# Four weight-residual subtractions moved from VectorE to GpSimd, and their ScalarE copies moved ahead, in a hybrid encoder block

## The chip, the core and the metric

The kernel runs on one core of one Trainium2 chip. The metric is the device time of one execution in microseconds (us). Before the change the median of three runs is 932.62 us (930.16 to 932.91).

## The reference, cut to what matters

The block takes 512 tokens of width 1024 and computes one layer in fp32. Its first part is one wide projection and what uses it:

```
proj = h @ w_in  -> [q | k | v | z | xBC | dt | gate logits (2 x D)]
branch A: sliding-window attention, 8 heads, 2 kv heads, window 128, ALiBi, sinks
branch B: Mamba-2 SSD: conv + silu of xBC, chunked scan, times silu(z), gated RMSNorm
mix = (sig(gA) * (yA @ w_out_attn) + sig(gS) * (yS @ w_out_ssd)) @ w_out
h1 = LN1(alpha * h + mix);  out = LN2(alpha * h1 + HierMoE(h1) + ple gate)
```

What the change touches is the projection. The kernel multiplies with TensorE's rounded fp32 type (fp32r), and to keep precision it splits each operand in two rounded parts: w = w_hi + w_lo and h = h_hi + h_lo. A product is then three matmuls: w_hi h_hi, w_hi h_lo and w_lo h_hi.

## The kernel before, in words

The columns of w_in that feed the projection come in 20 pieces of 256 columns (seq 0 to 19): 0 to 4 are xBC, 5 is k and v, 6 and 7 are q, 8 to 11 are z, 12 to 19 are the gates. A piece is 128 x 2048 fp32, 1 MB. It passes through four steps:

1. SyncE's queue loads it into ring slot seq % 4 (line 544). The load of piece seq waits until the piece that had the slot four places earlier has been used: for piece 10 until the second q tile is projected (semaphore pe_q at 2), for 11 until the fourth (pe_q at 4), for 12 until two z tiles are (pe_z at 2), for 13 until four are (pe_z at 4).
2. ScalarE rounds it into another slot: `part(seq)`, which waits for the load, then copies (an instruction CAST at line 1094) and raises w_hi.
3. GpSimd computes w_lo = w - w_hi in place: `rest(seq)`, one TENSOR_TENSOR of 128 x 2048 at line 668, behind w_hi, and raises w_lo. For pieces 10 to 13 it is VectorE that does this, in two halves of 128 x 1024 each: `rest_half`, line 1518.
4. TensorE (line 736) waits for w_lo and projects.

Each engine works through its own instructions in the written order, so a wait of one instruction holds all that stand behind it on that engine.

The stretch at issue lies between the q projections and the SSD part, about 125 to 210 us. It is a loop over n = 0 to 7, which interleaves attention with the z projection; each n is one half of the heads of one token tile of 128 (n = 0 and 1 have one key tile, the others two).

- TensorE: z projection of n (two groups of 24 matmuls of 256 columns, line 736), scores of n + 1 (line 794), attend(n - 1), which multiplies the probabilities with v (line 825), then `probs_t(n)`, the transposes of the probabilities (line 812), which wait for prob_ready.
- VectorE: `softmax_in(n)` (lines 1483 to 1490: scores plus bias, maximum, sink), then, when ScalarE has the exponentials, `softmax_out(n)` (lines 1499 to 1501: sum, reciprocal, multiply, which raises prob_ready), then `silu_z(n)` (line 1507), then for n above 0 one `rest_half`.
- ScalarE: `softmax_exp(n)` (lines 1187 and 1189), `z_tanh(n)` (line 1179), attn_out(n - 1) and probs_out(n) (copies out of PSUM, line 1094), then for even n one `part`: piece 10 behind n = 0, 11 behind n = 2, 12 behind n = 4, 13 behind n = 6.

Ahead of the loop ScalarE copies k, v and the four q tiles out of PSUM, and behind the second q tile computes the exponential of dt (lines 1169 and 1171), on which a chain of small VectorE operations waits (lines 1458 to 1468), which stands before `softmax_in(0)` on VectorE. GpSimd has no instruction between rest(9) and rest(14).

Of the kernel before, what the change touches and what calls it, by code (L numbers as in the profile page):

```python
# [17 lines left out]
ALU = mybir.AluOpType  # L18
ACT = mybir.ActivationFunctionType
F32 = mybir.dt.float32  # L20
# [70 lines left out]
PROJ = 20  # L91
HI_OF = [(4, 5, 8, 9, 10, 11)[seq % 6] if seq < 12 else 4 + seq % 2 for seq in range(PROJ)]
H_SLOT = 6
SLOT_OF = [seq % 4 for seq in range(PROJ)] + [*range(10)]
GATE_SLOT = 8
DVE_RESTS = (10, 14)


def uses():
# [121 lines left out]
def block_kernel(nc, aps, out):  # L221
    with ExitStack() as ctx:
        def sem(name):
            return ctx.enter_context(nc.semaphore(name))
# [21 lines left out]
        def shaped(base, pattern, rounded=False, **k):  # L246
            n = 1
            for v in k.values():
                n *= v
            if rounded:  # L250
                words = ring_r[:, base:base + n] if base < RING else arena_r[:, base - RING:base - RING + n]
            else:
                words = at(base, n)
            return words.rearrange(pattern, **k)
# [8 lines left out]
        ring = shaped(R_RING, "p (s k n) -> p s k n", s=SLOTS, k=KD, n=256)  # L263
# [193 lines left out]
        s_w_hi = sem("w_hi")  # L457
        s_w_lo = sem("w_lo")
# [33 lines left out]
        def bank(key, n=512, banks=1):  # L492
            b = plan[key][0]
            flat = psum[:, b:b + banks, :].rearrange("p b n -> p (b n)")
            return flat[:, 0:n]
# [13 lines left out]
        def arrived(eng, seq):  # L509
            eng.wait_ge(slot_in[SLOT_OF[seq]], 16 * landings(SLOT_OF[seq], seq))  # L510

        def w_parts(seq):

            return ring_parts[:, HI_OF[seq]], ring_parts[:, SLOT_OF[seq]]

        def z_part(n):

            i, c = 2 * (n % 2), 256 * (n // 2)
            return sz[:, i:i + 2, c:c + 256]
# [95 lines left out]
        def _(pool):  # L615
# [48 lines left out]
            def rest(seq):  # L664

                hi, lo = w_parts(seq)
                pool.wait_ge(s_w_hi, seq + 1)
                g.tensor_tensor(lo, ring[:, SLOT_OF[seq]], hi.bitcast(F32), ALU.subtract).then_inc(s_w_lo, 1)  # L668
# [8 lines left out]
            pool.wait_ge(s_pe_hT, 2 * NT)  # L677
            for i in range(NT):
                g.tensor_scalar(h[:, i, :], h[:, i, :], ALPHA, None, ALU.mult).then_inc(s_ah_ready, 1)
            for seq in range(8, DVE_RESTS[0]):  # L680
                rest(seq)
            pool.wait_ge(s_w_lo, DVE_RESTS[1])
            for seq in range(DVE_RESTS[1], PROJ):
                rest(seq)
            pool.wait_ge(s_pe_yT, NT)
            for dst, name, landed in ((A1w, "ln1_w", s_ln1_in), (A1b, "ln1_b", s_ln1_in), (bple, "b_ple_gate", s_bple_in)):
# [403 lines left out]
        def _(act):  # L1090
            A = nc.scalar.activation

            def copy(dst, src):
                return nc.scalar.copy(dst, src)  # L1094
# [32 lines left out]
            def part(seq):  # L1127

                arrived(act, seq)
                if seq >= 6:  # L1130
                    name, value = USED[seq - 6 if seq < 14 else seq - 2]
                    act.wait_ge(sems[name], value)
                copy(w_parts(seq)[0], ring[:, SLOT_OF[seq]]).then_inc(s_w_hi, 1)
# [29 lines left out]
            for j in range(4):  # L1163
                act.wait_ge(s_pe_q, j + 1)
                copy(qT[:, j, :], bank(("q", j))).then_inc(s_q_read, 1)
                if j == 1:

                    act.wait_ge(s_dt_exp_in, 1)
                    A(dta.rearrange("p i n -> p (i n)"), dta.rearrange("p i n -> p (i n)"), ACT.Exp)\
                        .then_inc(s_dt_exp, 1)  # L1170
                    A(a_row, a_row, ACT.Exp).then_inc(s_dt_exp, 1)
# [3 lines left out]
            def z_tanh(n):  # L1175
                act.wait_ge(s_pe_z, n + 1)
                if n == 0:
                    act.wait_ge(s_silu_done, NX)
                A(z_part(n), bank(("z", n)).rearrange("p (i n) -> p i n", i=2), ACT.Tanh, scale=0.5)\
                    .then_inc(s_tz_done, 1)  # L1180

            def softmax_exp(n):
                w = 256 if n >= 2 else P
                act.wait_ge(s_nmax_ready, n + 1)
                a = att[:, n % 2]
                for m in range(4):
                    A(prob[:, m, 0:w], prob[:, m, 0:w], ACT.Exp, bias=a[:, 1, m:m + 1],
                      accum_out=a[:, 3, m:m + 1])
                A(a[:, 2, :], a[:, 2, :], ACT.Exp).then_inc(s_exp_done, 1)

            def probs_out(n):
                act.wait_ge(s_pe_pt, n + 1)
                if n:
                    act.wait_ge(s_pe_av, n)
                w = 2 if n >= 2 else 1
                copy(probT[:, :, 0:w, :], bank(("pt", n), D, 2).rearrange("p (m w t) -> p m w t", m=4, w=2)[:, :, 0:w, :])\
                    .then_inc(s_pt_read, 1)

            def attn_out(n):
                i, hf = divmod(n, 2)  # L1200
                act.wait_ge(s_pe_av, n + 1)
                if n == 0:
                    act.wait_ge(s_zeroed, 16 * ZERO_DMAS)
                copy(yaT[:, 2 * hf:2 * hf + 2, i * P:(i + 1) * P], bank(("av", n), 256).rearrange("p (j t) -> p j t", j=2))\
                    .then_inc(s_av_read, 1)

            for n in range(8):
                softmax_exp(n)
                z_tanh(n)
                if n:  # L1210
                    attn_out(n - 1)
                probs_out(n)
                if n % 2 == 0:
                    part(DVE_RESTS[0] + n // 2)
            attn_out(7)

            def gate_tanh(g):
# [114 lines left out]
        def _(dve):  # L1332
            v = nc.vector
# [140 lines left out]
            def softmax_in(n):  # L1474
                i, hf = divmod(n, 2)
                w = 256 if i else P
                a = att[:, n % 2]
                dve.wait_ge(s_pe_sc, n + 1)
                if n:
                    dve.wait_ge(s_pe_pt, n)  # L1480
                o = bank(("sc", n), D, 2).rearrange("p (m w) -> p m w", m=4)[:, :, 0:w]
                pr = prob[:, :, 0:w]
                v.scalar_tensor_tensor(pr, o, HD ** -0.5, bias[:, 4 * hf:4 * hf + 4, 256 - w:256], ALU.mult, ALU.add)\
                    .then_inc(s_sc_read, 1)
                dve.wait_ge(s_sc_read, seen(s_sc_read))
                link(v.tensor_reduce(a[:, 0, :], pr, AX.X, ALU.max))
                two = lambda r: a[:, r, :].rearrange("p (g j) -> p g j", g=2)
                link(v.tensor_tensor(two(0), two(0), sink_v[:, :, hf, :], ALU.max))
                link(v.tensor_tensor(two(2), sink_v[:, :, hf, :], two(0), ALU.subtract))
                v.tensor_scalar(a[:, 1, :], a[:, 0, :], -1.0, None, ALU.mult)\  # L1490
                    .then_inc(s_nmax_ready, 1)
                dve.wait_ge(s_nmax_ready, seen(s_nmax_ready))

            def softmax_out(n):
                w = 256 if n >= 2 else P
                a = att[:, n % 2]
                pr = prob[:, :, 0:w]
                dve.wait_ge(s_exp_done, n + 1)
                link(v.tensor_tensor(a[:, 4, :], a[:, 2, :], a[:, 3, :], ALU.add))
                link(v.reciprocal(a[:, 5, :], a[:, 4, :]))  # L1500
                v.tensor_tensor(pr, pr, a[:, 5, :].unsqueeze(2).broadcast_to([P, 4, w]), ALU.mult)\
                    .then_inc(s_prob_ready, 1)
                dve.wait_ge(s_prob_ready, seen(s_prob_ready))

            def silu_z(n):
                dve.wait_ge(s_tz_done, n + 1)
                v.scalar_tensor_tensor(z_part(n), z_part(n), 1.0, bank(("z", n)).rearrange("p (i n) -> p i n", i=2),
                                       ALU.add, ALU.mult).then_inc(s_z_read, 1)
                dve.wait_ge(s_z_read, seen(s_z_read))

            def rest_half(seq, part):

                hi, lo = w_parts(seq)
                ks = slice(4 * part, 4 * part + 4)
                if part == 0:
                    dve.wait_ge(s_w_lo, seq)
                    dve.wait_ge(s_w_hi, seq + 1)
                ins = v.tensor_tensor(lo[:, ks], ring[:, SLOT_OF[seq], ks], hi[:, ks].bitcast(F32), ALU.subtract)
                if part == 1:
                    ins.then_inc(s_w_lo, 1)  # L1520

            for n in range(8):
                softmax_in(n)
                softmax_out(n)
                silu_z(n)
                if n:
                    rest_half(DVE_RESTS[0] + (n - 1) // 2, (n - 1) % 2)
            rest_half(DVE_RESTS[1] - 1, 1)

            heads = lambda t: t.rearrange("p (h e) -> p h e", e=SP)  # L1530
            per_head = lambda r, n=16: r.unsqueeze(2).broadcast_to([r.shape[0], n, SP])
# [353 lines left out]
```

## Time and profile before

| what | value |
|---|---|
| median of three runs | 932.62 us |
| the profiled execution's own time | 932.91 us |
| its span | 931.2 us |
| TensorE (PE) busy | 836.2 us, 90% |
| VectorE (DVE) busy | 427.1 us, 46% |
| ScalarE (ACT) busy | 177.2 us, 19% |
| GpSimd (POOL) busy | 135.2 us, 15% |
| chain of work that ended last | PE 87%, DVE 7%, DMA 2% |

The span is the time between the first and the last recorded instruction; the execution's own time is 1.7 us longer. Busy shares are averages over stages with different limits. PE is the matmuls of TensorE, PEld its weight loads, SP the SyncE queue that issues loads. L736 is line 736 of the kernel. A value in brackets behind a row is how long the engine sat idle before it and whose work ended the idle time. The profile shows each instruction's start and duration, and "x8" that eight instructions in a row are merged in one line.

### The profile page before, as it was taken

Reading aid. Unit: us, or ns where it says so; the run is one execution under the profiler, and the core shown is the slowest. Engines: PE = TensorE matmul, PEld = TensorE weight load, DVE = VectorE, ACT = ScalarE, POOL = GpSimd, SP = SyncE. Lnnn points to the kernel's source line nnn. Section 1 sums busy time; section 2 is a strip of 40 time slices with the busy share of each in tenths; the row PEclk is TensorE's granted clock in tenths of the full one; section 3 lists DMA queues with packets and bytes.
Section 4 is the critical chain, followed back from the end, with each engine's and each line's share of the span. In section 5 each row is a group of like instructions: output and inputs, shape, how many; then the busy total and the mean of one; then the engine's idle time right before and its main releaser. Section 6 shows DMA issues by size and latency. Waiting matters only on the chain.

```text
span 931.2 us, 11302 instructions
## 1 busy us (share of the span) xinstructions
PE 836.2 (90%) x4489; PEld 580.3 (62%) x4489; DVE 427.1 (46%) x788; ACT 177.2 (19%) x331; POOL 135.2 (15%) x70
## 2 busy tenths in 40 slices
PE   0499999999999999999999998999999999999900
PEld 0388789988888884444449887565655565565500
DVE  5999525676888862121547732121112211121137
ACT  4222225553223210000001010111111111111122
POOL 6734740000312300000005000000000000000042
PEclk9999999999999999999999999999999999999965
DMA  9524132121112217121009190569999999999352
GB/s 304 204 90 92 52 102 74 47 90 39 55 48 66 68 63 298 45 91 45 1 11 351 46 315 2 181 207 358 360 364 364 357 361 363 363 358 361 130 195 99
DMA packets 119296, 163.42 MB, mean 176 GB/s; under 512 B 14412, under 2 KB 102614, under 8 KB 118742
## 3 DMA queue, kind: packets, MB, share of 16 engines
q1 hardware_dynamic: 113184, 139.68, 45.7%
q0 software_dynamic: 3072, 12.63, 3.8%
q10 hardware_dynamic: 2998, 10.53, 2.8%
q8 instruction: 29, 0.48, 0.2%
q14 instruction: 13, 0.11, 0.0%
HBM read 148.15 MB, written 14.68 MB: 175 GB/s over the span
## 4 chain that ended last, share of the span: by engine, by line
PE 87%; DVE 7%; DMA 2%; issue 2%; ACT 1%; POOL 1%; ACTq 0%; SPq 0%; DVEq 0%; POOLq 0%
PE psum L736 25%; PE psum L1014 14%; PE psum L1026 12%; PE psum L1041 6%; PE psum L945 6%; PE psum L935 6%; PE psum L984 4%; PE psum L926 3%; DVE arena L1380 2%; PE psum L875 2%; DVE arena L1379 2%; PE psum L895 1%; ACT arena L1094 1%; PE psum L986 1%; PE psum L825 1%
## 5 line engine op out<-in xcount | busy, mean ns | idle before, releaser
L736 PE MATMUL psum<-ring_r 128*128 128x512 f32 (+1 forms) x768 | 210.1, 358 | 2.6 <-DVE arena L1565 1.3
L736 PEld LDWEIGHTS psum<-ring_r 128*128 128x128 f32 x768 | 136.8, 190 | 26.1 <-issue 2.4
L1014 PEld LDWEIGHTS psum<-arena 128*128 128x128 f32 x1088 | 125.5, 194 | 28.4 <-issue 25.2
L1014 PE MATMUL psum<-arena 128*128 128x128 f32 x1088 | 131.6, 280 | 2.9 <-DVE arena L1718 2.9
L1094 ACT COPY arena<-psum 128x512 f32<-128x512 f32 (+3 forms) x104 | 58.6, 583 | 354.2 <-PE psum L952 139.8
L1026 PE MATMUL psum<-ring,arena 128*64 128x512 f32 x512 | 113.4, 595 | 7.9 <-ACT arena L1094 7.9
L668 POOL TENSOR_TENSOR ring_r<-ring,ring_r 128x2048 fp32r<-128x2048 f32 x16 | 75.2, 4703 | 206.6 <-ACT ring_r L1094 206.6
L736 PE MATMUL psum<-arena_r,ring_r 128*128 128x512 f32 x256 | 100.5, 392 | 0.0
L1813 DVE SCALAR_TENSOR_TENSOR arena<-arena,psum 128x256 f32<-128x256 f32 x16 | 6.7, 422 | 186.5 <-ACT arena L1270 186.5
L1026 PEld LDWEIGHTS psum<-ring,arena 128*64 128x64 f32 x512 | 37.1, 137 | 73.9 <-issue 65.5
L699 POOL DMA_INDIRECT ring<-y_rows,rowsU x8 | 10.1, 1265 | 389.4 <-ACT arena L1094 387.2
L1041 PE MATMUL psum<-ring,arena 128*64 128x512 f32 x256 | 58.5, 598 | 0.9 <-issue 0.9
L984 PE MATMUL psum<-arena 128*128 128x256 f32 x256 | 58.1, 380 | 0.3 <-DVE arena L1718 0.3
L945 PE MATMUL psum<-ring,arena 128*128 128x512 f32 x128 | 55.2, 593 | 1.6 <-DVE arena L1648 1.6
L935 PE MATMUL psum<-arena,ring 128*128 128x512 f32 x128 | 55.1, 592 | 0.0
L736 PEld LDWEIGHTS psum<-arena_r,ring_r 128*128 128x128 f32 x256 | 48.5, 190 | 9.7
L984 PEld LDWEIGHTS psum<-arena 128*128 128x128 f32 x256 | 48.4, 190 | 7.1 <-issue 0.7
L945 PEld LDWEIGHTS psum<-ring,arena 128*128 128x128 f32 x128 | 24.2, 190 | 32.5 <-issue 30.1
L935 PEld LDWEIGHTS psum<-arena,ring 128*128 128x128 f32 x128 | 24.3, 190 | 30.6 <-issue 30.6
L1822 DVE COPY arena<-psum 128x512 f32<-128x512 f32 x16 | 11.1, 692 | 69.0 <-PE psum L1041 69.0
L736 PE MATMUL psum<-ring_r,arena_r 128*128 128x256 f32 (+1 forms) x144 | 41.3, 295 | 0.0
L1094 ACT CAST ring_r<-ring 128x2048 fp32r<-128x2048 f32 x20 | 37.9, 1897 | 4.5 <-DMA ring<-in_w_in_dram 4.4
(241 smaller groups left out, 873.3 us busy)
## 6 DMA issues: line engine op xcount, KB each, us to landing
ring<-in_w_exp_gate_dram SPq DMA_DIRECT2D x32, 1024.0 KB, 12.2
ring<-in_w_exp_up_dram SPq DMA_DIRECT2D x32, 1024.0 KB, 12.5
ring<-in_w_exp_down_dram SPq DMA_DIRECT2D x32, 1024.0 KB, 9.1
ring<-in_w_in_dram SPq DMA_DIRECT2D x18, 1024.0 KB, 5.2
y_rows<-arena ACTq DMA_DIRECT2D x16, 512.0 KB, 7.6
y_rows<-arena POOLq DMA_DIRECT2D x4, 1024.0 KB, 7.3
ring<-in_w_out_ssd_dram SPq DMA_DIRECT2D x4, 1024.0 KB, 8.1
ring<-in_w_out_dram SPq DMA_DIRECT2D x4, 1024.0 KB, 10.6
```

What stands on the lines that cost most here:

```text
L668: g.tensor_tensor(lo, ring[:, SLOT_OF[seq]], hi.bitcast(F32), ALU.subtract).then_inc(s_w_lo, 1)
L736: t = mm(o, a, b, start=(first and j == 0), stop=(last and j == 2))
L875: t = mm(o[:, m * P:(m + 1) * P], dta[:, c, hh:hh + 1].broadcast_to([P, P]), upper, start=True, stop=True)
L926: t = mm(o, ringN[:, s, j % 2, n * P:(n + 1) * P], yaT[:, j, :], start=(j == 0), stop=(j == 3))
L935: t = mm(o, ringN[:, s, k % 2, n * P:(n + 1) * P], yT[:, :, k, :], start=(k == 0), stop=(k == KD - 1))
L945: t = mm(o, mixT[:, k, i * P:(i + 1) * P], ringN[:, s, k % 2, b * 512:(b + 1) * 512], start=(k == 0), stop=(k == KD - 1))
L984: mm(o[:, 0:PS], hT[:, k, i * P:(i + 1) * P], pgw[s % 2][:, k, :], start=(k == 0), stop=(k == KD - 1))
L1014: t = mm(o[:, k, :], h[:, i, c:c + P], onehot[:, buf, i, :], start=(i == 0), stop=(i == NT - 1))
L1026: t = mm(psum[sides[half], u % 2, :], xgT[:, buf, k, sides[half]], ring[:, s:s + 2, k, :], start=(k == 0), stop=(k == KD - 1))
L1041: t = mm(psum[sides[half], 4 + b, :], eactT[:, u % 2, k, sides[half]], ringN[:, s, k, b * 512:(b + 1) * 512], start=(k == 0), stop=(k == 1))
L1094: return nc.scalar.copy(dst, src)
L1379: link(v.scalar_tensor_tensor(x[:, i, :], x[:, i, :], mva[:, i, 0:1], w, ALU.subtract, ALU.mult))
```

## The change

VectorE's `rest_half` is deleted, with its eight calls. GpSimd does `rest(seq)` for 8 to 19 without a break. ScalarE's `part` moves ahead: piece 10 now stands behind the copy of the second q tile (and ahead of the exponentials of dt), 11 behind the copy of the fourth (and ahead of the copy of v and of `softmax_exp(0)`), 12 behind `z_tanh(1)`, 13 behind `z_tanh(3)`, both ahead of the two copies of their n. Loads, slots and what each `part` waits for are as before.

```
-DVE_RESTS = (10, 14)
...
             for i in range(NT):
                 g.tensor_scalar(h[:, i, :], h[:, i, :], ALPHA, None, ALU.mult).then_inc(s_ah_ready, 1)
-            for seq in range(8, DVE_RESTS[0]):
-                rest(seq)
-            pool.wait_ge(s_w_lo, DVE_RESTS[1])
-            for seq in range(DVE_RESTS[1], PROJ):
+            for seq in range(8, PROJ):
                 rest(seq)
...
                 act.wait_ge(s_pe_q, j + 1)
                 copy(qT[:, j, :], bank(("q", j))).then_inc(s_q_read, 1)
+                if j % 2:
+                    part(10 + j // 2)
...
                 A(z_part(n), bank(("z", n)).rearrange("p (i n) -> p i n", i=2), ACT.Tanh, scale=0.5)\
                     .then_inc(s_tz_done, 1)
+                if n in (1, 3):
+                    part(12 + n // 2)
...
                 probs_out(n)
-                if n % 2 == 0:
-                    part(DVE_RESTS[0] + n // 2)
             attn_out(7)
...
-            def rest_half(seq, part):
-
-                hi, lo = w_parts(seq)
-                ks = slice(4 * part, 4 * part + 4)
-                if part == 0:
-                    dve.wait_ge(s_w_lo, seq)
-                    dve.wait_ge(s_w_hi, seq + 1)
-                ins = v.tensor_tensor(lo[:, ks], ring[:, SLOT_OF[seq], ks], hi[:, ks].bitcast(F32), ALU.subtract)
-                if part == 1:
-                    ins.then_inc(s_w_lo, 1)
-
             for n in range(8):
                 softmax_in(n)
                 softmax_out(n)
                 silu_z(n)
-                if n:
-                    rest_half(DVE_RESTS[0] + (n - 1) // 2, (n - 1) % 2)
-            rest_half(DVE_RESTS[1] - 1, 1)
```

## Rows read from the trace of the kernel before

**Rows 1.** Busy time by engine, 145 to 210 us; then PEclk, DMA share, GB/s.
```profile
145.00:210.00 65.00, 63.87 (x550) 59.19 (x550) 44.85 (x72) 35.72 (x89) 0.00 (x0) 1.00 0.21 66
```

**Rows 2.** Groups by line, 137 to 210 us: busy us, mean ns, idle before.
```profile
L1518 DVE TENSOR_TENSOR ring_r<-ring,ring_r 128x1024 fp32r<-128x1024 f32 x8 | 9.7, 1224 | 0.2
```

**Rows 3.** Timeline of TensorE's matmuls: start us, duration us, instruction.
```profile
144.86 0.66 PE L812 MATMUL psum<-arena 128*128 128x128 f32 x4
...
151.19 1.14 PE L794 MATMUL psum<-arena 64*128 64x256 f32 x8
...
160.94 1.09 PE L812 MATMUL psum<-arena 128*128 128x128 f32 x8
...
167.71 1.14 PE L794 MATMUL psum<-arena 64*128 64x256 f32 x8
...
179.64 1.09 PE L812 MATMUL psum<-arena 128*128 128x128 f32 x8
```

**Rows 4.** Timeline of ScalarE, 119 to 160 us.
```profile
119.64 1.92 ACT L1094 CAST ring_r<-ring 128x2048 fp32r<-128x2048 f32 x1 [4.45 <-DMA ring<-in_w_in_dram]
...
125.49 0.58 ACT L1094 COPY arena<-psum 128x512 f32<-128x512 f32 x1 [3.45 <-PE psum L736]
...
136.94 1.07 ACT L1094 COPY arena<-psum 128x512 f32<-128x512 f32 x2 [4.86 <-PE psum L736]
140.50 0.40 ACT L1187 ACTIVATE arena<-arena 128x128 f32<-128x128 f32 x1 [2.48 <-DVE arena L1490]
...
156.97 0.51 ACT L1187 ACTIVATE arena<-arena 128x256 f32<-128x256 f32 x1 [2.84 <-DVE arena L1490]
...
158.96 0.19 ACT L1189 ACTIVATE arena<-arena 128x4 f32<-128x4 f32 x1
```

**Rows 5.** Timeline of VectorE, 126 to 161 us.
```profile
126.93 0.20 DVE L1458 TENSOR_SCALAR arena<-arena 128x64 f32<-128x64 f32 x1 [0.50 <-ACT arena L1171]
...
138.45 0.69 DVE L1483 SCALAR_TENSOR_TENSOR arena<-psum,arena 128x512 f32<-128x512 f32 x1 [7.17 <-PE psum L794]
...
142.36 0.17 DVE L1499 TENSOR_TENSOR arena<-arena 128x4 f32<-128x4 f32 x1 [1.89 <-ACT arena L1189]
...
142.77 0.69 DVE L1501 TENSOR_TENSOR arena<-arena 128x512 f32<-128x512 f32 x1
...
159.66 1.23 DVE L1501 TENSOR_TENSOR arena<-arena 128x1024 f32<-128x1024 f32 x1
```

**Rows 6.** Timelines of GpSimd and VectorE at two rests of GpSimd.
```profile
42.72 4.56 POOL L668 TENSOR_TENSOR ring_r<-ring,ring_r 128x2048 fp32r<-128x2048 f32 x1 [5.20 <-ACT ring_r L1094]
...
42.94 4.50 DVE L1409 TENSOR_TENSOR arena_r<-arena,arena_r 128x128 fp32r<-128x128 f32 x1 [1.00 <-ACT arena_r L1094]
...
245.38 4.54 POOL L668 TENSOR_TENSOR ring_r<-ring,ring_r 128x2048 fp32r<-128x2048 f32 x1 [9.21 <-ACT ring_r L1094]
...
248.10 2.90 DVE L1555 TENSOR_TENSOR arena<-arena 128x1024 f32<-128x1024 f32 x1
```

**Rows 7.** DMA issues, 100 to 215, 125 to 126, 136 to 138 us: KB, us to landing.
```profile
ring<-in_w_in_dram SPq DMA_DIRECT2D x7, 1024.0 KB, 5.1
...
ring<-in_w_in_dram SPq DMA_DIRECT2D x1, 1024.0 KB, 4.9
...
ring<-in_w_in_dram SPq DMA_DIRECT2D x1, 1024.0 KB, 6.6
```

**Rows 8.** TensorE's last matmuls, three pairs of line 736, and one window as in rows 1.
```profile
882.95 3.65 PE L1041 MATMUL psum<-ring,arena 128*64 128x512 f32 x16 [0.89 <-issue]
...
892.00:893.00 1.00, 0.00 (x0) 0.00 (x0) 0.00 (x0) 0.19 (x1) 0.00 (x0) 0.50 0.00 0
...
42.64 1.05 PE L736 MATMUL psum<-ring_r 128*128 128x512 f32 x2
...
45.20 0.76 PE L736 MATMUL psum<-ring_r 128*128 128x512 f32 x2
...
120.30 0.62 PE L736 MATMUL psum<-ring_r 128*128 128x512 f32 x2
```

## The prediction, on record before the changed kernel ran

> **What bounds the kernel now.** I read the chain of waits first: it runs through TensorE almost throughout, so the question for each edit is whether TensorE comes to wait. In the stretch that the change touches, the busy times by window show TensorE's matmuls at 63.87 of 65 us from 145 to 210 us, at full granted clock, with VectorE at 44.85 and ScalarE at 35.72 [rows 1]. The stage is TensorE's, with 1.1 us of idle time in it. So what leaves VectorE here buys nothing by itself: the eight halves that go are 9.7 us of VectorE [rows 2], all beside matmuls. The most that could be won is the idle 1.1 us.
>
> What matters is how near each `probs_t(n)` runs to its probabilities. For n = 0, TensorE starts the transposes at 144.86 [rows 3]; the probabilities were ready at 142.77 + 0.69 = 143.46 [rows 5], 1.4 us of slack. For n = 2, TensorE starts at 160.94 [rows 3] and the probabilities come at 159.66 + 1.23 = 160.89 [rows 5]: no slack. A delay of ScalarE or VectorE of a microsecond or two at an even n therefore shows in the time.
>
> **Part by part: the early casts.** A cast is 1.9 us wherever it stands [rows 4]. What is new is its wait. In the old place, behind `probs_out` of n = 0, 2, 4, 6, piece 10 had landed long before. In the new place each `part` comes up on ScalarE at the moment that its load is issued: the load of piece 10 waits for the second q tile and so does the copy in front of `part(10)`; piece 11 with the fourth q tile, 12 with z tile 1, 13 with z tile 3. ScalarE then stands through the whole load. Piece 9 shows it already now: idle 4.45 us, released by the DMA [rows 4]. Seven loads of this size around here land in 5.1 us in the median, those of pieces 10 and 11 in 4.9 and 6.6 [rows 7]. I take 5.5, between the median and the longest, since several of the four lie above the median; 4.9 and 6.6 are the ends for the range. Queued behind the waiting casts are the exponentials of dt (10), the copy of v and `softmax_exp(0)` (11), and attn_out, probs_out and `softmax_exp(n + 1)` (12 and 13). SP's queue and its order are untouched; loads only follow TensorE.
>
> **Part by part: the rests on GpSimd.** One is 4.56 us [rows 6] instead of two halves of 1.22 [rows 2]. No projection waits for it: piece 10 has its w_lo at about 138, and is used near 170. Its price is elsewhere. While GpSimd subtracts, VectorE instructions that read two operands in SBUF don't run: the one of 128 x 128 at 42.94 took 4.50 us and ended at 47.44, just after GpSimd's (42.72 + 4.56 = 47.28), and the one of 128 x 1024 at 248.10 took 2.90 and ended at 251.00, 1.08 after GpSimd's 249.92 [rows 6]. It stands until GpSimd is done, then takes its own time. All of `softmax_out` is of this kind but the reciprocal (lines 1499 and 1501). Rests follow their casts at once, and the casts now stand just ahead of `softmax_exp`, so each rest 11, 12, 13 is under way when `softmax_out` is due. Before, GpSimd was idle in this stage. The bounds of this cost: nothing, if short operations slip past and the long one too; or the remainder of GpSimd's instruction, about 2.4, 1.6 and 1.2 us below. I take the whole remainder, as both rows do.
>
> The Trainium skill bears on how short an operation may be and still be held: "SBUF — State Buffer", section "Who interferes with whom", says that a VectorE instruction with two SBUF inputs contends with a GpSimd instruction that reads SBUF, and that whoever comes second is blocked for the whole instruction of the other. The trace's shortest case is 128 x 128; the first held one here is 128 x 4. If that one and the reciprocal slipped past, each of the three stalls would be 0.4 us shorter, and the sum 10.1 in place of the one below.
>
> **The sum, along the clock of the profile.** The second q tile is copied at 125.49 [rows 4]. Load 10 lands at 131.0, cast to 132.9, rest 10 on GpSimd to 137.5. The dt chain (some 4.4 us from 126.93 [rows 5]) begins 6 us later, is held by rest 10 and ends near 141; `softmax_in(0)`, due at 138.45 [rows 5], comes 2.7 us late and has its result at 143.1. That costs nothing, because ScalarE can't use it: it is in the next wait, and if that cover were gone the 2.7 less the slack of 1.4 would show.
>
> *Stall at n = 0.* Fourth q tile at 136.9 [rows 4], load 11 at 142.4, cast to 144.3, copy of v to 144.8, exponentials (140.50 to the next VectorE step at 142.36, 1.75 of work [rows 4, 5]) to 146.5. GpSimd subtracts from 144.35 to 148.95, so the `softmax_out` of 1.1 [rows 5] ends at 150.05. TensorE, there at 144.8, waits 5.3 us (2.9 without GpSimd).
>
> *Stall at n = 2.* z tile 1 is done at 151.19 + 5.3 = 156.5 [rows 3]. Load 12 at 162.0, cast to 163.95, two copies (the wider 0.58, as at 125.49 [rows 4]; 0.8 to 0.9 together) to 164.8, exponentials (156.97 to 159.15 [rows 4], 2.15) to 166.95. GpSimd to 168.6, `softmax_out` of 1.65 [rows 5] to 170.25. TensorE is there at 160.94 + 5.3 = 166.2 and waits 4.1.
>
> *Stall at n = 4.* z tile 3 at 167.71 + 9.4 = 177.1 [rows 3]. Load 13 at 182.6, cast to 184.5, copies (0.4 and 1.0) to 185.85, exponentials to 188.0, GpSimd to 189.2, `softmax_out` to 190.85. TensorE is there at 179.64 + 9.4 = 189.05 [rows 3] and waits 1.85. At odd n the probabilities come before TensorE as now, since `part` stands behind their `softmax_exp`, and from n = 5 nothing is added.
>
> Sum: 5.3 + 4.1 + 1.85 = 11.3 us, and nothing further on gives it back, as pieces 14 to 19 and all that follows hang on TensorE's own progress. Against the profiled execution (932.91) this is 944.2; that one lies 0.3 above the median, so against the median I forecast 944.0. With every load at 4.9 the same steps give 9.5, with every load at 6.6 they give 14.6.
>
> **Rivals.**
> (a) GpSimd doesn't hold VectorE in `softmax_out`. Then only the waits for loads are left: 3.0 + 2.5 + 0.8 = 6.3 us, 939. Against it are both pairs of [rows 6]; for it, that no row has an operation of four elements.
> (b) The stalls come as forecast and TensorE's clock falls in them. The last matmuls end at 886.6 and the granted clock is 0.50 (1.2 GHz) from 892 on [rows 8], so an idle time of about 5.4 us was enough there; the first stall is 5.3. What it would cost: behind the idle stretches of the start the pair of matmuls at 42.64 took 1.05 us, the one at 45.20 took 0.76, and one at 120.30 takes 0.62 [rows 8]. So at least 3 us, by an estimate 4, go at about half the pace, which costs 2 us for one fall and 4 for two: 946 to 948. The Trainium skill says in "TensorE: Matmul & The Clock Gate", Part 1, that idle time brings the lower clock and only sustained work ends it; by that the first stall could well be long enough, and this rival holds.
> (c) Not slower. VectorE sets the pace of the stage: at n = 2 the probabilities come 0.05 us before TensorE, and without the halves VectorE reaches each `softmax_in` earlier. It would win what TensorE idles now, 1.1 us [rows 1]: 931.5, which can't be told from no change. It decides if ScalarE's wait for a load is under about 1 us, so that it fits in the 1.4 us of slack. Against it: the waits would have to be 3 to 4 us shorter than the 4.45 that piece 9 has [rows 4].
> (d) The change doesn't do what it says, because ScalarE's wait is absorbed elsewhere (the load in fact issued earlier than the tile's end): a partial cost, 934 to 938.
>
> **How the numbers follow.** A difference under 0.3% (2.8 us) can't be told from no change for this kernel. Chances: forecast 0.56, (b) 0.22, (a) 0.12, (d) 0.05, (c) 0.05. Slower by over 0.3% takes the first three and part of (d): 0.93; within 0.3% 0.05; faster by over 0.3% 0.02, as TensorE's idle time in the stage is less than that. The range runs from (a) with short loads, 938.5, to (b), 948.
>
> **What would show it.** In the changed kernel's timeline ScalarE should have four casts each with about 5 us of idle time before it, released by the DMA; GpSimd four rests of 4.6 near 133, 144, 164 and 185; VectorE's line 1499 at n = 0, 2 and 4 with durations of 1 to 2.5 us instead of 0.17; and TensorE three idle times ahead of line 812 of about 5.3, 4.1 and 1.9, released by line 1501, with none from n = 5. The granted clock between 140 and 180 tells (b). The dt chain should be late without anyone on TensorE waiting. Wrong would be: no idle time of TensorE at line 812, or casts that don't wait.

## The result, and the profile after

The changed kernel takes 948.64 us in the median of four runs (947.05 to 949.88), against 931.78 before. With three further runs of it (946.27 to 948.98) the ratio of the means is 1.0177, with a 95% interval of 1.0156 to 1.0198. By the medians it is slower by 16.9 us, where 11.3 were forecast, and lies 0.6 us above the range; that 0.6 is less than the spread of the runs, the 5.6 between 16.9 and 11.3 is not.

The profiled execution has a span of 947.1 us, 15.9 more than before. All of it arises between about 137 and 225 us. From the first score matmul of n = 0 to attend(7) TensorE needed 71.2 us before (137.63 to 208.82) and needs 87.8 now (137.44 to 225.20), 16.6 more; the parts ahead of it and behind it are 0.2 and 0.5 us shorter in this execution. TensorE's timeline in that stretch, with start us, duration us, instruction and the idle time ahead of it:

```profile
150.82 1.11 PE L808 MATMUL psum<-arena 128*128 128x128 f32 x4 [6.08 <-DVE arena L1499]
...
173.54 1.97 PE L808 MATMUL psum<-arena 128*128 128x128 f32 x8 [4.66 <-DVE arena L1499]
...
196.00 1.10 PE L808 MATMUL psum<-arena 128*128 128x128 f32 x8 [1.39 <-DVE arena L1499]
```

These are `probs_t(0)`, `probs_t(2)` and `probs_t(4)`; line numbers are up to 20 lower than in [rows 3]. They wait for VectorE's last operation of `softmax_out`, 12.1 us in all. Before, the same transposes had no idle time ahead of them. The odd n and those from 5 on have none now either.

Who holds VectorE? Three timelines of the same stretch, ScalarE's casts, GpSimd's rests and VectorE's first operation of `softmax_out`:

```profile
143.33 1.90 ACT L1090 CAST ring_r<-ring 128x2048 fp32r<-128x2048 f32 x1 [6.00 <-DMA ring<-in_w_in_dram]
...
165.50 1.91 ACT L1090 CAST ring_r<-ring 128x2048 fp32r<-128x2048 f32 x1 [5.89 <-DMA ring<-in_w_in_dram]
...
187.90 1.90 ACT L1090 CAST ring_r<-ring 128x2048 fp32r<-128x2048 f32 x1 [4.58 <-DMA ring<-in_w_in_dram]
...
145.31 4.50 POOL L667 TENSOR_TENSOR ring_r<-ring,ring_r 128x2048 fp32r<-128x2048 f32 x1 [8.26 <-ACT ring_r L1090]
167.49 4.50 POOL L667 TENSOR_TENSOR ring_r<-ring,ring_r 128x2048 fp32r<-128x2048 f32 x1 [17.68 <-ACT ring_r L1090]
189.88 4.57 POOL L667 TENSOR_TENSOR ring_r<-ring,ring_r 128x2048 fp32r<-128x2048 f32 x1 [17.89 <-ACT ring_r L1090]
...
147.46 2.37 DVE L1497 TENSOR_TENSOR arena<-arena 128x4 f32<-128x4 f32 x1 [4.14 <-ACT arena L1189]
...
170.33 1.68 DVE L1497 TENSOR_TENSOR arena<-arena 128x4 f32<-128x4 f32 x1 [5.89 <-ACT arena L1189]
...
193.16 1.32 DVE L1497 TENSOR_TENSOR arena<-arena 128x4 f32<-128x4 f32 x1 [3.65 <-ACT arena L1189]
```

Read them in threes: a cast, its rest, and the operation of VectorE that meets the rest. The first cast begins after 6.0 us of waiting for its load; its rest runs on GpSimd from 145.31 to 149.81; VectorE's operation, four numbers a partition, is ready to start at 147.46 and ends at 149.83. That same form took 0.17 us before [rows 5]. The second and third triple repeat it.

Stalls of 12.1 us leave 4.5 of the stage's 16.6 unexplained. They are in the granted clock, the third column from the end of the windows (window, its length, busy time of PE, PEld, DVE, ACT, POOL, clock, DMA share, GB/s), and in the pace of the projection right after a stall:

```profile
147.00:148.00 1.00, 0.00 (x0) 0.00 (x0) 0.54 (x1) 0.84 (x4) 1.00 (x1) 0.97 0.00 0
148.00:149.00 1.00, 0.00 (x0) 0.00 (x0) 1.00 (x1) 0.00 (x0) 1.00 (x1) 0.50 0.00 0
154.00:155.00 1.00, 1.00 (x8) 1.00 (x7) 0.09 (x1) 0.88 (x5) 0.00 (x0) 0.62 0.00 0
155.00:156.00 1.00, 1.00 (x11) 1.00 (x10) 0.03 (x1) 0.87 (x6) 0.00 (x0) 1.00 0.00 0
...
172.00:173.00 1.00, 0.00 (x0) 0.00 (x0) 0.93 (x3) 0.00 (x0) 0.00 (x0) 0.50 0.00 0
178.00:179.00 1.00, 1.00 (x8) 1.00 (x7) 0.62 (x4) 0.24 (x1) 0.00 (x0) 0.67 0.00 0
...
152.38 0.63 PE L732 MATMUL psum<-ring_r 128*128 128x256 f32 x2
...
154.87 0.40 PE L732 MATMUL psum<-ring_r 128*128 128x256 f32 x2
...
158.90 1.13 PE L790 MATMUL psum<-arena 64*128 64x256 f32 x8
...
182.62 1.13 PE L790 MATMUL psum<-arena 64*128 64x256 f32 x8
```

TensorE stopped at 144.75. The clock fell to 0.50 (1.2 GHz) at about 147.95, and came back at about 154.8 (the window 154 to 155 has 0.62, so 0.76 us of it at 0.50), 3.9 us after TensorE resumed at 150.82. In that time three matmuls of 256 columns came every 0.64 us instead of every 0.36. The second stall did the same: low until about 178.7, 5.1 us after the restart at 173.54. What that cost is read from the same work before and after. From `probs_t(0)` to the next scores TensorE takes 8.08 us (150.82 to 158.90) where it took 6.33 (144.86 to 151.19 in [rows 3]), and from `probs_t(2)` 9.08 (173.54 to 182.62) where it took 6.77 (160.94 to 167.71): 1.8 and 2.3 us, together 4.1. That all but closes the account: 12.1 + 4.1 = 16.2 of 16.6. The third stall, 1.4 us, has no fall.

The page of the changed kernel tells the same in its chain:

```profile
PE 83%; DVE 8%; DMA 4%; ACT 2%; issue 2%; POOL 0%; ACTq 0%; SPq 0%; DVEq 0%; POOLq 0%
```

DMA had 2% before. GpSimd stands at 0% although it holds VectorE: a held operation counts as VectorE's own time.

### The profile page after: what moved, and what is told of

Read it like the earlier page. It is cut to its first block, busy times and chain, and to the rows that moved or that the text cites. A ratio compares the mean times of both kernels' runs of the same rounds, so it can differ in the third digit from the quotient of the medians.

```text
span 947.1 us, 11294 instructions
## 1 busy us (share of the span) xinstructions
PE 840.8 (89%) x4489; PEld 584.5 (62%) x4489; DVE 426.3 (45%) x780; ACT 176.5 (19%) x331; POOL 151.3 (16%) x74
## 4 chain that ended last, share of the span: by engine, by line
PE 83%; DVE 8%; DMA 4%; ACT 2%; issue 2%; POOL 0%; ACTq 0%; SPq 0%; DVEq 0%; POOLq 0%
PE psum L732 23%; PE psum L1010 14%; PE psum L1022 12%; PE psum L1037 6%; PE psum L941 6%; PE psum L931 6%; PE psum L980 4%; PE psum L922 3%; DMA ring<-in_w_in_dram 2%; DVE arena L1378 2%; ACT arena L1090 2%; DVE arena L1377 2%; PE psum L871 2%; PE psum L891 1%; PE psum L982 1%
## 5 line engine op out<-in xcount | busy, mean ns | idle before, releaser
L732 PE MATMUL psum<-ring_r 128*128 128x512 f32 (+1 forms) x768 | 213.2, 363 | 2.6 <-DVE arena L1549 1.3
L732 PEld LDWEIGHTS psum<-ring_r 128*128 128x128 f32 x768 | 139.4, 194 | 26.1 <-issue 2.4
L667 POOL TENSOR_TENSOR ring_r<-ring,ring_r 128x2048 fp32r<-128x2048 f32 x20 | 93.4, 4670 | 205.3 <-ACT ring_r L1090 205.3
L695 POOL DMA_INDIRECT ring<-y_rows,rowsU x8 | 8.1, 1017 | 389.4 <-ACT arena L1090 387.2
## 6 DMA issues: line engine op xcount, KB each, us to landing
ring<-in_w_exp_gate_dram SPq DMA_DIRECT2D x32, 1024.0 KB, 12.1
```

The source lines that it names most:

```text
L732: t = mm(o, a, b, start=(first and j == 0), stop=(last and j == 2))
```

## The experiments

The theory after the result has three causes: (1) ScalarE waits for loads in front of `softmax_exp`, (2) GpSimd's rests hold VectorE in `softmax_out`, (3) TensorE's clock falls in the long stalls and the next projection runs slowly. The rivals each give one cause the whole.

**e1: only the casts go back.** ScalarE's `part` stands behind n = 0, 2, 4, 6 again.

```
-                if j % 2:
-                    part(10 + j // 2)
...
-                if n in (1, 3):
-                    part(12 + n // 2)
...
                 probs_out(n)
+                if n % 2 == 0:
+                    part(10 + n // 2)
```

> ScalarE's casts of pieces 10 to 13 stand behind n = 0, 2, 4, 6 again, as in the kernel before; their rests stay on GpSimd. Theory A (three causes: waits for loads on ScalarE, GpSimd holding VectorE, and TensorE's clock falling in the long stalls): no cast waits; GpSimd's four rests now meet softmax_out at the odd n, four stalls of TensorE of 0.7 to 2 us, together about 4.7, the clock stays at 1.00, so about 936.5. Rival B (the work on GpSimd is what costs): still about 948. Rival C (only the waits for loads cost): 931.8, as before.

Measured: 949.59 us, ratio 1.0191 (1.0174 to 1.0208). No wait for the loads of pieces 10 to 13 is left, and the kernel is no faster than the changed one. The size that I had given to the hold was wrong. VectorE's timeline of e1, then TensorE's, and a window behind its second stall:

```profile
148.66 2.94 DVE L1495 TENSOR_TENSOR arena<-arena 128x4 f32<-128x4 f32 x1 [1.93 <-ACT arena L1185]
...
165.05 4.49 DVE L1486 TENSOR_SCALAR arena<-arena 128x4 f32<-128x4 f32 x1
...
188.53 4.50 DVE L1486 TENSOR_SCALAR arena<-arena 128x4 f32<-128x4 f32 x1
...
173.54 0.66 PE L808 MATMUL psum<-arena 128*128 128x128 f32 x4 [3.21 <-DVE arena L1497]
...
197.02 1.09 PE L808 MATMUL psum<-arena 128*128 128x128 f32 x8 [3.21 <-DVE arena L1497]
...
220.50 1.75 PE L808 MATMUL psum<-arena 128*128 128x128 f32 x7 [4.28 <-DVE arena L1497]
...
174.00:175.00 1.00, 1.00 (x9) 1.00 (x8) 0.42 (x2) 0.32 (x1) 0.00 (x0) 0.74 0.00 0
```

GpSimd's rests ran from 164.93 and 188.42 here, 0.1 us ahead of the last operation of `softmax_in`, a TENSOR_SCALAR of four numbers with a single operand in SBUF. It was held to the end, 4.5 us, for 0.17 us of work. I had let `softmax_in` slip through just before the rest. So the four stalls (with one of 0.71 at n = 1) are 11.4 us instead of 4.7, and the clock fell three times, at n = 3 and 5 only 0.9 and 1.4 us after TensorE had resumed. The last time, ahead of the SSD part, it stayed low until about 229.1 us, 8.6 us after TensorE had resumed; from attend(7) to the end this execution takes 726.4 us instead of 722.4. GpSimd alone can cost as much as the whole change.

**e2: only the casts move, VectorE does the rests.** The kernel before, with its `rest_half`, and ScalarE's three edits of the change.

> The casts of pieces 10 to 13 stand early, as in the changed kernel, and VectorE does their rests in halves, as in the kernel before. Theory A: ScalarE waits 4.6 to 6 us for each load; stalls of 4.1 us at n = 0, 3.5 at n = 2, 0.5 at n = 4, together 8.1. If the first two still let the clock fall, 2 us come with each: 940 without a fall, 944 with two. Rival B (GpSimd is what costs): 932. Rival C (only the waits for loads): 948.

Measured: 945.40 us, ratio 1.0146 (1.0129 to 1.0163). A cast of this kernel and the first two stalls:

```profile
141.40 1.90 ACT L1094 CAST ring_r<-ring 128x2048 fp32r<-128x2048 f32 x1 [5.96 <-DMA ring<-in_w_in_dram]
...
146.69 1.12 PE L812 MATMUL psum<-arena 128*128 128x128 f32 x4 [3.85 <-DVE arena L1503]
...
166.95 1.97 PE L812 MATMUL psum<-arena 128*128 128x128 f32 x8 [2.91 <-DVE arena L1503]
...
167.00:168.00 1.00, 1.00 (x5) 1.00 (x6) 0.96 (x2) 0.00 (x0) 0.00 (x0) 0.50 0.00 0
```

Stalls of 7.3 us against 8.1 expected, and both let the clock fall, even the one of 2.9 us. The waits for loads by themselves make 13.4 us in the median. The profiled execution was the fastest of the five (940.3), and its stage is 10.2 us longer than before; the others lie at 944.4 to 945.9, with a mean granted clock of 0.969 against 0.972, so with more time at the lower clock. No trace shows where that lies.

**e3: the stalls filled.** The changed kernel, with matmuls that nobody reads in front of the wait of `probs_t(0)` and `probs_t(2)`.

```
+                if n in FILL:                      # FILL = {0: 44, 2: 30}
+                    pe.wait_ge(s_sc_read, 1)
+                    for f in range(FILL[n]):
+                        mm(psum[:, 5, 0:256], hT_hi[:, f % KD, 0:P], hT_hi[:, f % KD, 0:256], start=True, stop=True)
                 pe.wait_ge(s_prob_ready, n + 1)
```

> The changed kernel, with matmuls whose results nobody reads ahead of the wait for the probabilities: 44 of 256 columns at n = 0 and 30 at n = 2, about 5.2 and 3.5 us at full clock, so inside the stalls of 6.1 and 4.7. Theory A: the granted clock stays at 1.00, and the 1.8 and 2.4 us that the two slow stretches cost come back: about 944.5 although more work is done. Rival D (the clock falls as a companion of the stall and costs nothing, since TensorE waits anyway): 948.5, or more by what the added matmuls overrun.

Measured: 944.40 us, ratio 1.0133 (1.011 to 1.0156). Nothing of the causes of the stalls was touched and TensorE does 74 matmuls more, and it is 4.2 us faster than the changed kernel. In the windows the clock never leaves 1.00:

```profile
137.00:225.00 88.00, 84.08 (x717) 77.91 (x716) 48.11 (x90) 38.15 (x102) 14.43 (x4) 1.00 0.20 61
```

From the first score matmul to attend(7) it needs 83.1 us instead of 87.8. Some of these 4.7 us are luck: ScalarE waited 4.8 us for load 12 in this execution and 5.9 in the changed kernel's. The medians, 4.2 us apart, and the pair e2 and e6 below carry cause 3 and its price.

**e6: e2 with its stalls filled** (28 matmuls at n = 0, 18 at n = 2).

> The kernel with early casts and VectorE's rests, with matmuls whose results nobody reads ahead of the wait for the probabilities: 28 of 256 columns at n = 0, 18 at n = 2, inside the stalls of 3.9 and 2.9 us. Theory A: the clock no longer falls, and the 1.5 to 2 us of each slow stretch come back: 941.5 against 945.4 without them. Rival D (the fall costs nothing): 945.4 or more.

Measured: 941.51 us, ratio 1.0104 (1.0084 to 1.0123): 3.9 us less than e2. In its profile the clock stays at 1.00, and the stage is 8.2 us longer than before, which is 2.2 us of stalls, some 5.5 of added matmuls (46 at 0.12) and 0.5 open.

**e4: no wait for the loads.** The changed kernel without the loads of pieces 11 to 13. ScalarE casts numbers of h and GpSimd subtracts from h, so both keep their size; the outputs aren't those of the reference.

> The changed kernel without the loads of pieces 11, 12 and 13: ScalarE casts numbers of h in their place, and GpSimd subtracts from h, so the casts and rests keep their size and don't wait for a load. Theory A: of the waits only that of piece 10 is left. GpSimd's rests now meet softmax_in and softmax_out earlier, with stalls of 2 to 3 us at n = 0 and at n = 2, clock at 1.00: about 936 to 937.5. Rival B (GpSimd is what costs): 948. Rival C (only the waits for loads): 932.

Measured: 943.95 us, ratio 1.0134 (1.0117 to 1.0151), against 937.5 at the most. The stalls of TensorE are again larger than I had them:

```profile
149.76 0.47 PE L817 MATMUL psum<-arena 128*128 128x128 f32 x1 [6.04 <-DVE arena L1511]
...
169.63 1.10 PE L817 MATMUL psum<-arena 128*128 128x128 f32 x8 [1.90 <-DVE arena L1511]
...
137.53 6.13 DVE L1474 SCALAR_TENSOR_TENSOR arena<-arena 128x64 f32<-128x64 f32 x7
...
162.98 2.25 DVE L1498 TENSOR_TENSOR arena<-arena 128x4 f32<-128x4 f32 x1
...
178.97 4.61 POOL L676 TENSOR_TENSOR ring_r<-arena,ring_r 128x2048 fp32r<-128x2048 f32 x1 [13.76 <-ACT ring_r L1099]
...
180.21 1.23 DVE L1493 SCALAR_TENSOR_TENSOR arena<-psum,arena 128x1024 f32<-128x1024 f32 x1 [1.59 <-PE psum L817]
181.47 1.22 DVE L1496 TENSOR_REDUCE arena<-arena 128x4 f32<-128x1024 f32 x1
182.72 0.88 DVE L1498 TENSOR_TENSOR arena<-arena 128x4 f32<-128x4 f32 x1
```

The stall at n = 0 comes from the chain of dt. The rest of piece 10 holds its first operation, the rest of piece 11 (138.19 to 142.80) its seven SCALAR_TENSOR_TENSOR, which took 6.13 us in place of 1.78 in the changed kernel, so `softmax_in(0)` starts at 144.70 instead of 141.30. At n = 2 a TENSOR_TENSOR of four numbers in `softmax_in(2)` is held for 2.25 us. The last four rows tell what GpSimd holds and what not. Beside its rest of 178.97 to 183.58 the operation that reads one operand in PSUM and one in SBUF took its usual 1.23 us, and the maximum, with one operand in SBUF, its usual 1.22; the TENSOR_TENSOR behind them, with two in SBUF, stood until 183.60.

**e7: neither.** As e4, but with VectorE's rests: early casts, no loads of 11 to 13, nothing on GpSimd.

> The kernel with early casts and VectorE's rests, without the loads of pieces 11 to 13 (ScalarE casts numbers of h, VectorE subtracts from h). Both causes are gone but for the wait for load 10. Theory A: no stall at n = 0, 2, 4, clock at 1.00: 932. Rival E (the order itself, with a cast of 1.9 us ahead of softmax_exp and of the copies, costs something): 934 to 938.

Measured: 931.24 us, ratio 0.9998 (0.9988 to 1.0007), and no idle time of TensorE ahead of the transposes of the probabilities. The order on ScalarE costs nothing by itself. With the three others this makes a square, in medians:

| | rests on VectorE | rests on GpSimd |
|---|---|---|
| casts early, no wait for loads 11 to 13 | 931.2 (e7) | 944.0 (e4) |
| casts early, waits for the loads | 945.4 (e2) | 948.6 (the change) |

Against e7 the hold alone makes 12.7 us, the waits alone 14.2, both together 17.4. They don't add up. Part of that is in the timelines: both delay the same transposes, so what one makes TensorE wait, the other need not add. How much of the medians the clock makes isn't shown. The traced executions have two falls in the change, two in e2 and one in e4; those of e2 and e4 were the fastest of their kernels, with a stage 10.2 and 9.9 us longer than before, and the other runs of both have a lower mean clock (0.969 against 0.972 and 0.973).

**e5: piece 10 alone as in the change.**

> Only piece 10 as in the changed kernel: cast behind the second q tile, rest on GpSimd. Pieces 11 to 13 as before (casts behind n = 2, 4, 6, rests on VectorE). Theory A: ScalarE's wait for load 10 delays the chain of dt, GpSimd's rest holds that chain, softmax_in(0) ends 2.7 us later than before, and as nothing hides this now, 1.2 us beyond the slack show at n = 0: 933.2, no fall of the clock. Rival (the wait of piece 10 is covered whatever follows): 932.0. Rival (any cast that waits costs several us): 937 or more.

Measured in eleven runs: 934.99 us, ratio 1.0034 (1.002 to 1.0048). The prediction had called this part free as long as ScalarE waits for load 11. Without that cover it shows:

```profile
133.81 4.36 DVE L1458 TENSOR_SCALAR arena<-arena 128x64 f32<-128x64 f32 x1 [6.06 <-ACT arena L1171]
...
147.42 0.66 PE L812 MATMUL psum<-arena 128*128 128x128 f32 x4 [1.64 <-DVE arena L1501]
```

The chain of dt is held at its first operation, again a TENSOR_SCALAR, and TensorE waits 1.6 us. The profiled execution bears 1.6 us out; the median lies 3.3 above the kernel before, with runs from 932.3 to 938.6. What the remaining 1.7 is stays open; the slowest run has the lowest mean clock of them (0.971 against 0.974), so in some executions the clock may fall here too.

**e9: the rests in quarters.** GpSimd's instruction of 128 x 2048 is cut in four of 128 x 512, for pieces 10 to 13.

```
-                g.tensor_tensor(lo, ring[:, SLOT_OF[seq]], hi.bitcast(F32), ALU.subtract).then_inc(s_w_lo, 1)
+                step = 2 if 10 <= seq < 14 else KD
+                for k in range(0, KD, step):
+                    ks = slice(k, k + step)
+                    ins = g.tensor_tensor(lo[:, ks], ring[:, SLOT_OF[seq], ks], hi[:, ks].bitcast(F32), ALU.subtract)
+                ins.then_inc(s_w_lo, 1)
```

> The changed kernel, with GpSimd's rests of pieces 10 to 13 cut in four instructions of 128 x 512 each. Theory A with a hold for one instruction: VectorE gets in between two quarters, each held operation waits at most 1.2 us, the stalls at n = 0 and 2 shrink by 1 to 1.5 us each, though the loads' waits stay: 945 to 946.5. Rival F (GpSimd keeps the port over back-to-back instructions): 948.5, with VectorE's line 1497 held for 1.3 to 2.4 us as in the changed kernel.

Measured: 948.65 us, ratio 1.0175 (1.0156 to 1.0195), as the changed kernel. By the time the rival wins; by the timeline of VectorE the hold is for one instruction and VectorE does get in between:

```profile
148.78 0.36 DVE L1501 TENSOR_TENSOR arena<-arena 128x4 f32<-128x4 f32 x1 [5.20 <-ACT arena L1193]
149.17 0.18 DVE L1502 RECIPROCAL arena<-arena 128x4 f32<-128x4 f32 x1
149.39 1.50 DVE L1503 TENSOR_TENSOR arena<-arena 128x512 f32<-128x512 f32 x1
```

The small operation is held 0.2 us and the large one 0.8, with GpSimd busy from 146.63 to 152.02. The stall at n = 0 is 5.0 us instead of 6.1; at n = 2 VectorE was held twice and nothing was won. The clock came back later after the restarts in this execution (4.5 and 5.4 us instead of 3.9 and 5.1), which took some 0.4 of the 1.1 us back, so the stage is 0.6 us shorter (87.2 instead of 87.8). That is less than the runs of one kernel differ by. The mechanism is shown, a gain in the kernel's time is not.

**e8: the same hold, at the kernel's start.** The hold also explains a row at the start of the kernel before. Timelines of VectorE and TensorE before the change:

```profile
26.85 4.21 DVE L1379 SCALAR_TENSOR_TENSOR arena<-arena 128x1024 f32<-128x1024 f32 x1
31.09 5.40 DVE L1380 SCALAR_TENSOR_TENSOR arena<-arena 128x1024 f32<-128x1024 f32 x1
...
36.54 3.68 PE L726 MATMUL psum<-arena 128*128 128x128 f32 x16 [8.91 <-DVE arena L1380]
```

Two operations of 1.3 us are stretched to 4.2 and 5.4 by GpSimd's rests of pieces 0 and 1 (24.49 to 35.41), and all of TensorE waits. One line ahead of those rests:

```
+            pool.wait_ge(s_h_ready, NT - 1)
             for seq in range(2):
                 rest(seq)
```

> The kernel before (without the change), with one more wait: GpSimd's rests of pieces 0 and 1 begin only when VectorE has normalised the first three tiles of h. Before, they run from 24.5 to 35.4 us and VectorE's two last norm operations, 1.3 us each, take 4.2 and 5.4 beside them, with TensorE idle for 8.9 us until they end. Theory A (GpSimd holds VectorE): those two take 1.3 each, h is ready near 29.6 instead of 36.5, rest 0 ends near 34.2, and the first projection starts at 34.5 instead of 41.6: the kernel takes 924 to 926. Rival (the rests are needed so early that their delay costs what the norm wins): 931 to 933.

Measured: 925.70 us, ratio 0.9928 (0.9908 to 0.9948). The same operations in e8:

```profile
27.29 1.28 DVE L1380 SCALAR_TENSOR_TENSOR arena<-arena 128x1024 f32<-128x1024 f32 x1
28.60 1.28 DVE L1381 SCALAR_TENSOR_TENSOR arena<-arena 128x1024 f32<-128x1024 f32 x1
...
29.94 3.67 PE L727 MATMUL psum<-arena 128*128 128x128 f32 x16 [1.87 <-DVE arena L1381]
```

The transposes of the last two tiles start at 29.9 instead of 36.5. GpSimd's two rests, which took 10.9 us beside these operations, take 9.05 now. The hold isn't gone, it meets operations that matter less: a TENSOR_SCALAR of 128 x 66 takes 3.93 us from 35.14 (0.20 before), and a SCALAR_TENSOR_TENSOR of 128 x 256 takes 6.71 from 39.31 (0.41 before). A wait added on GpSimd makes the kernel 6.6 us faster than before the change.

**e10: and the idle 1.1 us at attend(7).** TensorE transposes x for the first SSD chunk ahead of attend(7).

> As e8, and TensorE transposes the first tiles of x for the SSD part ahead of attend(7) instead of behind it, so that it has work while ScalarE copies the last probabilities. Before, TensorE idles 1.1 us there. Theory: 1 us less than e8, 923 to 925. Rival: the copy of the transposes now waits for the same PSUM banks or for ScalarE, and nothing is won: as e8.

Measured: 924.69 us, ratio 0.9919 (0.9899 to 0.9939). The idle time ahead of attend(7) is 0.23 us instead of 1.10:

```profile
201.42 1.58 PE L826 MATMUL psum<-arena 128*64 128x128 f32 x16 [0.23 <-ACT arena L1101]
```

The 1 us between e8 and e10 is within what their intervals leave open. Both beat the kernel before and the changed one.

## Why the prediction was wrong, point by point

**What bounds the stage: right as far as it was tried.** TensorE was busy for 70.1 of the stage's 71.2 us before, so the eight halves taken from VectorE could give back 1.1 us at the most; no run takes them away without giving them to GpSimd. e7, with them still on VectorE and no stall, runs like the kernel before. Rival (c) and rival (d) are out, as all four casts wait 4.6 to 6.0 us for their loads, and rival (a) by the rows of line 1497.

**The waits for the loads: right in kind, short in size.** I took 5.5 us to landing for each. Pieces 11 and 12 landed 6.6 and 6.5 us after their issue, 10 and 13 in 5.2. The row for piece 11 had said 6.6 before [rows 7], and I averaged it away; the loads of pieces 12 and 13 took 6.0 and 5.7 before, so the four had a mean of 5.8. The longer loads are most of why the first two stalls are 6.1 and 4.7 instead of 5.3 and 4.1, and the shorter one of why the third is 1.4 instead of 1.85: 12.1 us instead of 11.3.

**The hold by GpSimd: right.** I had it at about 2.4, 1.6 and 1.2 us; line 1497 was held 2.2, 1.5 and 1.15 longer than its 0.17. The Trainium skill's rule that I weighed beside it ("SBUF — State Buffer", "Who interferes with whom") holds here down to four numbers a partition. The same section also lists `tensor_scalar` among the operations that can take both ports with one operand, under conditions, and so can contend; e1 (4.49 us for 128 x 4) and e5 (4.36 us for 128 x 64) bear it out. The prediction had stated the hold for two operands in SBUF alone, and yet counted on it for the first operation of the dt chain, a `tensor_scalar` too; that one took 4.37 us in the changed kernel. e1's expectation fell by the time at which `softmax_in` meets the rest.

**The clock: this is the step that failed.** The prediction took from the kernel's end that 5.4 us of idle time were enough for a fall, set that beside a first stall of 5.3, and gave the fall 0.22. So the sum held nothing for the clock. The row at the end only shows that 5.4 us were enough, not that less isn't. In the changed kernel the clock fell 3.2 and 3.0 us after TensorE had stopped, in e2 in stalls of 3.85 and 2.91. The stalls of 4.66 and 2.91 were far below my mark, and both had a fall. Nor is the 5.4 a fixed delay: at the same place in the changed kernel, behind the same last matmuls, the fall comes 2.7 us after their end (902.99 to about 905.7).

```profile
899.34 3.65 PE L1037 MATMUL psum<-ring,arena 128*64 128x512 f32 x16 [0.88 <-issue]
...
905.00:906.00 1.00, 0.00 (x0) 0.00 (x0) 0.00 (x0) 0.00 (x0) 0.00 (x0) 0.85 0.92 373
```

The price in the rival, 2 us a fall, was right: 1.8 and 2.3. e3 shows that it is real time, as filling the stalls gave 4.2 us back, and e6 3.9.

**The range.** Its upper end was rival (b) with loads at 5.5. Longer loads and two falls are not alternatives; they come together, since a longer load makes a longer stall. 14.6 for loads of 6.6 and 4 for two falls would have put the end at 951.

**Piece 10: right that it was hidden**, and the price of losing the cover, 1.3 us, is 1.6 in e5's trace; its median says 3.3, of which half stays open.

## What to carry to other kernels

An instruction that waits for a load costs what stands behind it in its engine's queue, so a cast belongs at the place where its load has landed, not at the place where its slot has come free. Work moved to GpSimd costs the VectorE operations that it overlaps and that read two operands in SBUF, or are a TENSOR_SCALAR, the rest of GpSimd's instruction, however small they are; look for VectorE rows far above their usual duration beside a GpSimd row, and let GpSimd start when VectorE's critical operations are through (e8). When a change makes TensorE wait for some microseconds, add the time at the lower clock to the sum, and don't take the one idle time that you saw with a fall as the least that brings one.

## What the runs showed of the hardware that I had not expected

- A VectorE TENSOR_SCALAR with one fp32 operand in SBUF is held by GpSimd as a TENSOR_TENSOR with two is: 4.49 us in place of 0.17 for 128 x 4 (e1). A TENSOR_REDUCE with one operand in SBUF and a SCALAR_TENSOR_TENSOR with one of its two in PSUM are not: 1.22 and 1.23 us beside a rest, as without it (e4).
- VectorE gets in between two back-to-back GpSimd instructions: with quarters it was held 0.2 and 0.8 us, while GpSimd was busy for 5.4.
- The time at 1.2 GHz after a stall varies: from 2.9 us (e2) over 3.9 and 5.1 (the change) to 8.6 (e1, ahead of the SSD part) from TensorE's restart. In this stretch of the traced executions stalls of 2.9 us and more had a fall, those of 1.9 us and less had none. A fall can come after the restart: 0.9 and 1.4 us after it behind the two stalls of 3.21 us in e1.
- At the kernel's start the pairs at 42.64 take 1.05 us [rows 8] in some executions, and 0.63 in others (e7, at 42.08), though the code up to there is the same; from the last transposes of h to the first score matmul the kernel before took 101.1 us and e7 99.3. The granted clock column says 1.00 for both.
